# Key projection of the prior tiles 5 to 13 computed from split operands, prepared by a rounding transfer and by GpSimd

## What was changed

`p1a` of tiles 5 to 13 uses split operands and three f32r matmuls for each block in place of one fp32 matmul. The tile's high half is loaded a second time from HBM by GpSimd's queue with a type change from f32 to f32r, into one of two new buffers (`xt_hi`); the low half is the difference, computed by GpSimd in place of the raw tile. ACT rounds the whole weight tile once to `klh`, and DVE once puts the difference over `klw`. The first five tiles stay as they were.

```diff
@@ -194,6 +194,7 @@
 LEAD = 2
 
 XT_RING, XK_RING = 3, 4
+HALVED, XH_RING = 5, 2
 
 SPLITS = [("X", k) for k in range(KM)] + [("O", k) for k in (4, 5, 6, 7, 0, 1, 2, 3)] \
     + [(n, k) for n in "FP" for k in range(KM)]
@@ -281,6 +282,12 @@
             add("p1rs", 0)
         if j == 1:
             add("root", "X")
+        if HALVED <= j + 2 < PRE:
+            add("p1cast", j + 2)
+        if j == HALVED - 2:
+            add("klhi")
+        if j == HALVED - 1:
+            add("kllo")
         if j < PRE:
             add("p1lr", j)
         if j == 1:
@@ -316,6 +323,8 @@
         if j % 2 and j + 2 < PRE:
             add("p1rs", (j + 1) // 2)
         beside(3 * j + 2)
+        if HALVED <= j + 2 < PRE:
+            add("p1lo", j + 2)
         if j == 0:
             add("split", 0)
         if j == 1:
@@ -551,7 +560,11 @@
         R_SIZE = nc.sbuf_bytes_remaining // 1024 * 1024
         r = region("r_region", R_SIZE)
         klw = r("klw", [P, KM, KL])
+        kll = r("kll", [P, KM, KL], f32r, at_=0)
         xt_raw = [r(f"xt_raw{s}", [P, KM * P]) for s in range(XT_RING)]
+        xt_lo = [r(f"xt_lo{s}", [P, KM * P], f32r, at_=KM * KL * 4 + s * KM * P * 4) for s in range(XT_RING)]
+        klh = r("klh", [P, KM, KL], f32r)
+        xt_hi = [r(f"xt_hi{s}", [P, KM * P], f32r) for s in range(XH_RING)]
         xk_raw = [r(f"xk_raw{s}", [P, D_MODEL]) for s in range(2)]
         lr_s = [r(f"lr_s{s}", [P, 3, LR_PAD]) for s in range(2)]
         lr_t = [r(f"lr_t{s}", [3 * LR_PAD, P], f32r) for s in range(2)]
@@ -602,6 +615,8 @@
         v_s2, v_gf2 = sem("v_s2"), sem("v_gf2")
         a_hi, v_lo = sem("a_hi"), sem("v_lo")
         a_klw, v_klw = sem("a_klw"), sem("v_klw")
+        a_klh, v_kll, p_xlo = sem("a_klh"), sem("v_kll"), sem("p_xlo")
+        xt_hi_in = [sem(f"xt_hi_in{s}") for s in range(XH_RING)]
         xt_in = [sem(f"xt_in{s}") for s in range(XT_RING)]
         xt_first = [sem(f"xt_first{h}") for h in range(2)]
         gates_in = sem("gates_in")
@@ -950,8 +965,24 @@
                     gp.wait_ge(p_ss, k - 1)
                 TT(ssq[:, 0:N], ssq[:, 0:N], sq[k % 2][:, 0:N], ALU.add).then_inc(p_ss, 1)
 
+            def p1cast(i):
+                s = i % XH_RING
+                if i - XH_RING >= HALVED:
+                    gp.wait_ge(t_kl, i - XH_RING + 1)
+                gp.dma_start(xt_hi[s][:], A["x_ch"][PRE - 1 - i, :, :]).then_inc(xt_hi_in[s], 16)
+
+            def p1lo(i):
+                s = i % XH_RING
+                gp.wait_ge(xt_in[i % XT_RING], 16 * (i // XT_RING + (i % XT_RING > 0)))
+                gp.wait_ge(xt_hi_in[s], 16 * ((i - HALVED) // XH_RING + 1))
+                TT(xt_lo[i % XT_RING][:], xt_raw[i % XT_RING][:], xt_hi[s][:].bitcast(f32), ALU.subtract).then_inc(p_xlo, 1)
+
             def step(what, *a):
-                if what == "tile":
+                if what == "p1cast":
+                    p1cast(*a)
+                elif what == "p1lo":
+                    p1lo(*a)
+                elif what == "tile":
                     t, s = a
                     if t == SMP:
                         decoding_tile(s)
@@ -1326,6 +1357,10 @@
                         act.wait_ge(kl_in[k // HB], 16)
                         A_(klw[:, k, :], kl_raw[:, k, :], ACT.Copy, scale=cols[:, W_RAW + k:W_RAW + k + 1]
                            ).then_inc(a_klw, 1)
+                elif what == "klhi":
+                    act.wait_ge(a_klw, KM // 2)
+                    act.wait_ge(v_klw, KM // 2)
+                    A_(klh[:, :, :], klw[:, :, :], ACT.Copy).then_inc(a_klh, 1)
                 elif what in ("p1sq", "p1rs", "p1lr", "p1b", "p1l", "p1d"):
                     p1(what, *a)
                 elif what == "gprep":
@@ -1739,6 +1774,10 @@
                         dve.wait_ge(kl_in[k // HB], 16)
                         V.tensor_scalar(klw[:, k, :], kl_raw[:, k, :], cols[:, W_RAW + k:W_RAW + k + 1], None, ALU.mult
                                         ).then_inc(v_klw, 1)
+                elif what == "kllo":
+                    dve.wait_ge(a_klh, 1)
+                    dve.wait_ge(t_kl, HALVED)
+                    V.tensor_tensor(kll[:, :, :], klw[:, :, :], klh[:, :, :].bitcast(f32), ALU.subtract).then_inc(v_kll, 1)
                 elif what in ("p1rs", "p1la", "p1b", "p1d"):
                     p1(what, *a)
                 elif what == "gprep":
@@ -1899,6 +1938,16 @@
                     if i:
                         pe.wait_ge(xt_in[i % XT_RING], 16 * (i // XT_RING + (i % XT_RING > 0)))
                     wait(pe, v_kt, i - 2)
+                    if i >= HALVED:
+                        pe.wait_ge(v_kll, 1)
+                        pe.wait_ge(p_xlo, i - HALVED + 1)
+                        o, m = (xt_hi[i % XH_RING], xt_lo[i % XT_RING]), (klh, kll)
+                        for k in range(KM):
+                            for x_, (a_, b_) in enumerate(THREE):
+                                mm = MM(ps[:, b, 0:KL], o[a_][:, k * P:k * P + P], m[b_][:, k, :],
+                                        start=(k == 0 and x_ == 0), stop=(k == KM - 1 and x_ == 2))
+                        mm.then_inc(t_kl, 1)
+                        return
                     for k in range(KM):
                         if i == 0:
                             pe.wait_ge((a_klw, v_klw)[k % 2], k // 2 + 1)
```

## The computation

```python
hn = rmsnorm(x, w_pre_mix)
z = hn @ w_in                      # keys k_g (256 columns) and low-rank gate lr_g (16 columns) among them
log_a = log_sigmoid(lr_g @ gla_gate_up + gla_gate_b) / 16
S_t = diag(a_t) S_{t-1} + k_t^T v_t ;  o_t = q_t S_t
mix = concat(gla, swa) @ w_out ; h = x + rmsnorm(mix)
h = h + rmsnorm((silu(f @ w_gate) * (f @ w_up)) @ w_down) ; h = h + sigmoid(h @ w_ple_gate) * (p @ w_ple_proj)
```

## Where the time went without the edit

| | before |
|---|---|
| time of the slowest core, median of 3 | 525.54 us (524.05 to 526.02) |
| span of the profiled execution, slowest core | 524.5 us |
| TensorE (PE) busy | 482.1 us, 92% |
| VectorE (DVE) busy | 320.5 us, 61% |
| ScalarE (ACT) busy | 255.9 us, 49% |
| GpSimd (POOL) busy | 47.1 us, 9% |
| DMA share of the first four slices of 13.1 us, in tenths | 7, 8, 9, 8 |
| median from issue to landing, `xt_raw` loads of 512 KB | 5.1 us |
| TensorE idle in 90 to 100, 120 to 130, 160 to 170, 170 to 180 us | 0.96, 1.55, 1.08, 0.38 us |

### Profiler output for the unedited kernel

The page is one execution under the profiler, slowest core; times in us unless marked ns, Lnnn a source line. Parts: engine busy times, 40 slices in busy tenths (PEclk is TensorE's granted clock), DMA queues, the critical chain, the costliest instruction groups (busy, mean ns, idle before and its releaser), DMA issues.

```text
span 524.5 us, 8783 instructions; the slowest of 8 cores (518.4 to 524.5 us)
## 1 busy us (share of the span) xinstructions
PE 482.1 (92%) x3418; PEld 439.4 (84%) x3418; DVE 320.5 (61%) x625; ACT 255.9 (49%) x518; POOL 47.1 (9%) x68
## 2 busy tenths in 40 slices
PE   1935999998998999899899899999999999999897
PEld 1724789797797788787799799999999999999797
DVE  1257045856476621869795968777777764443594
ACT  2455155585575532222576845545444444444561
POOL 0000000012003312454010000000000000010000
PEclk9967999999999999999999899999999999999999
DMA  7898153644522443333356245555555655555531
GB/s 192 256 305 279 42 197 137 229 127 195 199 84 65 136 131 112 102 109 114 102 191 198 83 156 167 179 184 183 178 184 177 187 175 191 171 184 177 164 112 53
DMA packets 28794, 84.02 MB, mean 160 GB/s; under 512 B 4112, under 2 KB 7088, under 8 KB 28752
## 3 DMA queue, kind: packets, MB, share of 16 engines
q1 hardware_dynamic: 28752, 83.45, 49.3%
HBM read 82.09 MB, written 1.47 MB: 159 GB/s over the span
## 4 chain that ended last, share of the span: by engine, by line
PE 74%; DVE 10%; ACT 6%; DMA 5%; issue 3%; SPq 1%; DVEq 0%; ACTq 0%
PE ps L1847 46%; PE ps L1942 8%; PE ps L1906 6%; PE ps L1826 4%; DMA xk_raw<-in_x_tok 3%; DMA w_raw<-in_w 2%; ACT wh L1001 2%; DVE wl L1376 2%; PE ps L1809 1%; PE ps L1965 1%; DVE la_h L1484 1%; DVE xl L1457 1%; PE ps L1881 1%; PE ps L1978 1%; PE ps L2052 1%
## 5 line engine op out<-in xcount | busy, mean ns | idle before, releaser
L1376 DVE TENSOR_TENSOR wl<-w_raw,wh 128x1024 fp32r<-128x1024 f32 x100 | 124.4, 1245 | 93.2 <-ACT wh L1001 93.0
L1847 PE MATMUL ps<-xh,wh 128*128 128x264 f32 (+1 forms) x576 | 165.7, 288 | 0.5 <-DVE wl L1376 0.5
L1847 PE MATMUL ps<-xl,wh 128*128 128x264 f32 (+1 forms) x576 | 164.3, 285 | 0.0
L1847 PE MATMUL ps<-xh,wl 128*128 128x264 f32 (+1 forms) x576 | 164.1, 285 | 0.0
L1001 ACT ACTIVATE wh<-w_raw 128x1024 fp32r<-128x1024 f32 x100 | 105.5, 1056 | 85.3 <-PE ps L1847 75.4
L1847 PEld LDWEIGHTS ps<-xh,wh 128*128 128x128 f32 x576 | 108.5, 188 | 1.3 <-DVE wl L1376 0.7
L1847 PEld LDWEIGHTS ps<-xl,wh 128*128 128x128 f32 x576 | 108.5, 188 | 0.1
L1847 PEld LDWEIGHTS ps<-xh,wl 128*128 128x128 f32 x576 | 108.1, 188 | 0.0
L1906 PE MATMUL ps<-klw,xt_raw 128*128 128x272 f32 x224 | 61.1, 432 | 12.3 <-DMA xt_raw<-in_x_ch 11.3
L1906 PEld LDWEIGHTS ps<-klw,xt_raw 128*128 128x128 f32 x224 | 46.6, 213 | 22.8 <-issue 12.6
L1942 PE MATMUL ps<-kt,xk 128*128 128x256 f32 x224 | 51.4, 382 | 1.6 <-DVE ptl L1505 1.6
(11 more groups left out here) (248 smaller groups left out, 613.2 us busy)
## 6 DMA issues: line engine op xcount, KB each, us to landing
w_raw<-in_w SPq DMA_DIRECT2D x106, 512.0 KB, 4.2
xk_raw<-in_x_tok SPq DMA_DIRECT2D x14, 512.0 KB, 5.7
xk<-in_x_tok SPq DMA_DIRECT2D x28, 256.0 KB, 2.8
xt_raw<-in_x_ch SPq DMA_DIRECT2D x13, 512.0 KB, 5.1
x<-in_x SPq DMA_DIRECT2D x2, 784.0 KB, 12.0
kl_raw<-in_w_kl SPq DMA_DIRECT2D x2, 544.0 KB, 8.9
out_y<-x SPq DMA_DIRECT2D x8, 132.0 KB, 1.7
xt_raw<-in_x_ch SPq DMA_DIRECT2D x2, 256.0 KB, 9.6
```

Of the source, the lines that this page charges most:

```text
L1376: V.tensor_tensor(wl[s][:], w_raw[s], wh[(SPLIT_COUNT[n] - 1) % LARGE][:].bitcast(f32), ALU.subtract).then_inc(w_lo, 1)
L1847: mm = MM(out, w[a][:, at * P:at * P + P], o[b], start=(first and x_ == 0), stop=(last and x_ == 2), skip_group_check=True)
```

## Expected

TensorE was taken to set the pace, almost never idle from 86 us to 163 us. The terms -5.9 + 1 + 1.2 + 0.5 + 0.7 = -2.5 us gave 523.0 us, range 519.5 to 528.0 with 8 chances in 10.

## On the chip

Run time went up by 2.4%.

The changed kernel took 538.42 us (median of 4 runs, 537.89 to 552.87) against 525.78 us for the kernel before on the same chip: a ratio of 1.0241, 95% interval 1.0203 to 1.0279, so 12.7 us slower.

A forecast was written before the change was run, and what follows sets the result against it.

The forecast's parts named there:

- Three f32r matmuls are cheaper than one fp32 matmul: Projection of tiles 5 to 13: 3.67 us in fp32, 3.01 us split, so 0.66 us less in each of nine tiles.
- "Nearly all": Of 5.9 us TensorE time saved over nine tiles, nearly all on the path, staying gained unless new waits take it.
- DVE held up by GpSimd: Nine GpSimd subtractions of 2.4 us, each holding DVE's decay chain by up to 1.2 us; 1.2 us counted in all.
- The weight tile's subtraction on DVE: DVE subtracts 128x2176 once between tiles 4 and 5, ahead of a decay: about 2.6 us, 1 us on the path.
- TensorE waiting for the second transfer, its landing and the subtraction: 8.3 us available against about 5.1 us landing, a microsecond of queue work and 2.4 us subtraction; 0.5 us of waiting.
- The first rounding transfer beside the loads at the start: It waits for nothing and goes out while DMA engines are 0.7 to 0.9 busy; 0.7 us.
- The strongest way to the other side: Slow GpSimd chain, TensorE waiting about a microsecond for each of nine tiles: 529 us; slower by over 0.5% given 0.23.

## Looking back

### Why the prediction was wrong

The forecast was 523.0 us, with 519.5 to 528.0 us as the range; the kernel took 538.42 us, 12.7 us slower than before. The main cause is GpSimd's subtraction of 128x1024 (`xt_lo`, the low half of a prior tile), nine times: while it runs, DVE's casts and its small scalar and two-input operations wait for its end, DVE hands the window scores and the gate operands to TensorE late, and behind most of the waits of over 2 us TensorE runs at half clock for 3.4 or 6.8 us. With the subtraction cut to 128 columns and all else of the change kept, the kernel was 0.54% slower than before instead of 2.41%. With the cut part computed by an instruction that TensorE does not wait for, it was back at 536.38 us (one execution), and TensorE's waits were at 13.2 us per core instead of 7.6 us.

- **Three f32r matmuls are cheaper than one fp32 matmul, 0.66 us for each tile.** Right. A small transposition on TensorE stands ahead of each prior tile. In a step with one tile and one weight unit, core 1 before, ahead of tiles 7 and 8:

```profile
109.58 0.27 PE L1911 MATMUL ps<-ident,lr_s 128*96 128x128 f32 x1
116.86 0.27 PE L1911 MATMUL ps<-ident,lr_s 128*96 128x128 f32 x1
```

and with the split and the shortened subtraction:

```profile
108.83 0.27 PE L1961 MATMUL ps<-ident,lr_s 128*96 128x128 f32 x1
115.48 0.27 PE L1961 MATMUL ps<-ident,lr_s 128*96 128x128 f32 x1
```

  7.28 us became 6.65 us, 0.63 us less.

- **"Nearly all" of the 5.9 us saved on TensorE counted as time off the path.** Wrong even without GpSimd's part. With the shortened subtraction, the nine changed tiles took 80.7 us on core 1 after 83.1 us before: 2.4 us saved of 5.8 us. In the long steps, where the window softmax is made, TensorE waited longer for DVE and ACT instead: from tile 6 to 7 15.5 us after 15.4 us, from tile 8 to 9 11.1 us as before. TensorE never idle for 20 us did not mean that the others had room to be 6 us faster.

- **DVE held up by GpSimd, counted as 1.2 us in all.** This is the term that failed. The mechanism was read rightly from the cast of 0.30 us that took 1.55 us beside the window normalisation. The size was not: it was set low with the reason that DVE has slack, and DVE was held for 8.4 us per core. DVE hands over in order, and one 128x2 operation that took 2.28 us instead of 0.17 us stood directly ahead of the window scores, for which TensorE then waited 3.73 us. With the subtraction's rest off TensorE's chain, and so without its latency, TensorE's waits were 5.6 us longer than with the short subtraction, 4.3 us went to the lower clock, and tile 13 was done 8.7 us later: that is the price of the hold, against 1.2 us. In the change itself tile 13 was done 10.9 us later than with the short subtraction. The Trainium skill, page SBUF — State Buffer, section Who interferes with whom, says that GpSimd and DVE share a pair of SBUF ports, that a DVE instruction with two SBUF inputs contends with a GpSimd instruction that reads SBUF, that copies, casts and scalar operations can take the shared pair in a two-port mode, and that in such a mode the one that issues first has the pair for its whole instruction while the other blocks. This trace agrees: holds of 2.28 us (scalar operation), 2.17 us (two inputs) and 1.89 us (cast), each ending within 0.2 us of GpSimd's subtraction.

- **The clock.** Not in the sum at all. Before, the granted clock is 1.00 from 80 to 180 us, with no wait above 1.2 us. In the changed kernel 100 to 110 us stand at 0.67 on core 1, around the end of the wait of 3.73 us, and up to 5.8 us of full-speed work are lost on average from 80 to 180 us. With the subtraction cut to 128 columns no wait was above 1.9 us and nothing was lost there. The clock was never changed by itself, so that the waits bring the lower clock is read from their order in time.

- **The weight tile's subtraction on DVE, counted as 1 us.** The prediction put it on DVE, ahead of a tile's decay. The size was about right, the engine was not. DVE's subtraction took 2.42 us from 86.38 us on core 1 and no wait of TensorE followed it. The 1.01 us that TensorE did wait (at 85.53 us, for the gate operand, with no such wait before) came ahead of it, after ACT had spent 2.01 us on rounding the weight tile, which the prediction did not price; that the one caused the other was read from the order of the work and not tried. The step from tile 4 to tile 5, where all this lies, took 8.6 us after 7.3 us, on every core.

- **TensorE waiting for the second transfer, its landing and the subtraction, counted as 0.5 us.** Undersized: a mean of 2.3 us, up to 4.2 us on one core. The rounding transfer landed in 6.8 us and not 5.1 us; issuing it held GpSimd for 0.57 us, where a microsecond was estimated. With the nine transfers added alone to the kernel before, TensorE's waits rose by only 0.6 us.

- **The first rounding transfer beside the loads at the start, counted as 0.7 us.** Undersized: 1.8 us. With that transfer held back, tile 4 came at 76.2 us, as in the kernel before (76.4), instead of 78.2 us; with two transfers at the start, in the kernel before plus the transfers, it came at 80.5 us.

- **The strongest way to the other side, 529 us, with a slow chain of transfer and subtraction and DVE blocked in every tile.** The second half of it is the right mechanism, but it was priced at one microsecond for each tile, without the clock, and so fell 9 us short.

### What to carry to other kernels

Work given to an idle GpSimd is not free for a busy DVE: here an instruction of 2.36 us on SBUF tiles made DVE operations of 0.17 us last up to 2.35 us, so its price is read from what stands behind that operation in DVE's order, not from DVE's idle share. When a wait of TensorE grows beyond the ones that the kernel has had, reckon with matmuls at half clock behind it: here 3.4 or 6.8 us at a time behind waits of over 2 us. And when TensorE is the bottleneck by a few per cent only, try the saving with the new cost taken out first: here even that bought 2.4 us of 5.8 us, and 1.8 us at the start and 1.3 us in the step that prepares the weight tile had already spent it.

### What the runs showed that was not expected

- A GpSimd subtraction of 128x1024 took 2.36 us as one instruction and 3.36 us as eight of 128 columns, with up to 5.96 us; single pieces of 0.45 us took 1.44 us when a DVE subtraction with two inputs had begun before them. With the pieces DVE was held less (3.2 us per core instead of 8.4 us) and TensorE waited longer for GpSimd (3.4 us instead of 2.3 us). The dies' median cores took 530.0 us, beside 529.8 us for the long instruction off the chain and 520.2 us for the kernel before.
- Rounding transfers from GpSimd's queue had a median of 6.8 us to landing on core 1 (4.1 to 8.4 us over its nine), plain loads of prior tiles of 512 KB from SyncE's queue 3.7 us between 80 and 185 us. Whether this is the rounding, the queue, or what else ran then was not separated.
- Nine GpSimd operations on 128x1024 cost 0.8% alone, with fp32 matmuls, and 1.9% within the change. Alone they were shorter (1.89 us instead of 2.36 us) and fell at other moments of DVE's work; adding up costs measured one by one would have missed this.
- After the changed part, between 197 and 216 us, seven of eight cores have a stretch of 3.4 us at half clock, in the changed kernel and in the one with the shortened subtraction, and one core in the kernel before: 1.3 us lost on average in both. No wait of TensorE over 1 us stands in the 30 us ahead of it. What sets that one off stays open.
